# Queueing the tail of a normalisation behind later matmuls in a four-layer trunk

## Chip, cores and metric

The kernel runs on 8 cores of one Trainium2 chip. Each core takes one prompt of 2,048 tokens and 16 of the 128 one-token samples, holds no state in common with the others and runs the whole trunk. The metric is the device time in microseconds (us) of the slowest core.

## What is computed

Four layers, each a mixer and a SwiGLU feed-forward network (FFN), on rows of 1,024 numbers. Even layers mix by pooling over 2, 4, 8 and 16 tokens, odd layers by a gated MLP that mixes chunks of 128 tokens.

```
for i in range(DEPTH):
    sh1, sc1, g1, sh2, sc2, g2 = _adaln(c, w_ada[i], b_ada[i])
    h = _rmsnorm(x, norm_mix[i]) * (1 + sc1) + sh1
    out = _pool_mixer(h, ...) if i % 2 == 0 else _gmlp_mixer(h, ...)
    x = x + g1 * out
    h = _rmsnorm(x, norm_ffn[i]) * (1 + sc2) + sh2
    ff = (jax.nn.silu(h @ ffn_w_gate[i]) * (h @ ffn_w_up[i])) @ ffn_w_down[i]
    x = x + g2 * ff
return _rmsnorm(x, norm_final), ...
```

## The kernel before

The residual `xT` and the normalised input `hT` stay in SBUF, feature-major, as 8 chunks of 128 features. Tokens are cut into five blocks: SB (the 16 samples) and b0 to b3 (512 prompt tokens each), always worked in the order SB, b0, b1, b2, b3 (`ORDER`). The program is a list of operations for each engine in program order; waits follow from which buffers an operation reads and writes. An engine never passes a waiting instruction, so the order in which the Python code records operations is the order on each engine.

A normalisation has two halves, both cut into nine pieces c = -1, 0 .. 7:

- `norm_a`: piece -1 reserves a PSUM bank and squares chunk 0 on ScalarE (ACT) into one of three `sq` buffers. Piece c is a matmul of that square with a matrix of ones (`sq,ones_m`), and then the square of chunk c+1.
- `norm_b`: piece -1 turns the sum into `rstd` with Ln and Exp on ACT. Piece c is a multiplication on VectorE (DVE, `tmp<-xT,Amod,rstd`), then an ACT pass that writes `hT` of chunk c.

In a layer's first normalisation the halves are called n1a and n1b, in its second n2a and n2b.

`pipeline` runs stages in steps. A stage handles block `order[step - offset]`; norm halves are co-stages of a host stage, with later offsets, and one piece of each is recorded after each of the host's eight output chunks. In the last steps the host has no block left, but its co-stages have. Then `pipeline` records all nine pieces of each at once. These are the orphans. For one host and its two co-stages there are two orphan steps: in the first, the a-half of b3 and the b-half of b2, interleaved (18 pieces); in the second, the b-half of b3 (9 pieces).

That happens at eight places, two in each layer:

- n1, whose host is the previous layer's last `make_down` stage (in layer 0 the load of x): the two orphan steps come ahead of the mixer's blocks b1 and b2, in `zpool` (pooling layers 0 and 2) or `v_stage` (gMLP layers 1 and 3). Each works through four tiles of 128 tokens a block. A `zpool` tile is 8 matmuls of 256 columns (`zA`), a copy on ACT and one on DVE, then 16 matmuls (`zB`) and two copies on DVE for the tile before. A `v_stage` tile (`vA`) is 32 matmuls of 256 columns, LayerNorm statistics on DVE (L806 to L810), Ln and Exp on ACT, one operation on DVE, an ACT pass into `arena`; then `vB` of two tiles before, 8 matmuls and 8 DVE operations into `wk`.
- n2, whose host is the mixer's output projection (`outp`): the orphan steps come after the pipeline's last block, ahead of `gate_up` of the FFN.

`gate_up` takes weight tiles t in turn, two columns each. For one column it goes through the five blocks: 8 gate matmuls and 8 up matmuls over the eight chunks of `hT`, Silu on ACT out of the gate's bank into an `sq` buffer, a product on DVE into `wk`. Matmuls are recorded by a helper at L346, transposes at L349, ACT operations at L357 and L360, DVE operations at L363, L366, L370, L372 and L376, weight loads (issued from POOL) at L331 and L338.

Of the kernel before, what the change touches and what calls it, by code (L numbers as in the profile page):

```python
# [169 lines left out]
def build_program(cfg):  # L170
# [221 lines left out]
        ACT(out, in_, AF.Ln, r=list(r) + [bONES], w=w, bias=epsc[0:npart, :], scale=1.0)  # L392
        ACT(out, out, AF.Exp, r=w, w=w, scale=-0.5)

    def pipeline(items, order, per_step=None):
        n = len(order)
        max_off = 0
        for it in items:
            max_off = max(max_off, it[1])
            if len(it) > 2:  # L400
                for _, co_off in it[2]:
                    max_off = max(max_off, co_off)
        for step in range(n + max_off):
            if per_step is not None:
                per_step()
            for it in items:
                fn, off = it[0], it[1]
                jj = step - off
                has_fn = 0 <= jj < n
                if len(it) > 2:  # L410
                    act = [(cf, order[step - co]) for cf, co in it[2] if 0 <= step - co < n]

                    def co(c, act=act):
                        for cf, bb in act:
                            cf(bb, c)
                    if has_fn:
                        fn(order[jj], co if act else None)
                    elif act:
                        for c in range(-1, 8):
                            co(c)  # L420
                elif has_fn:
                    fn(order[jj])

# [235 lines left out]
    def make_pool(i):  # L659
# [63 lines left out]
        def zpool(b):  # L723
            if b == SB:
                s, gv = get_w()
                bk = alloc_bank()
                for tile in range(2):
                    if HPRE:
                        hsrc, hbufs = hbuf[tile], hb[tile]
                    else:  # L730
                        DMA("sync", R1[0:120, :], sp[j, 8 * tile:8 * tile + 8].rearrange("b t d -> (b t) d"), "hist",
                            w=[bR1])
                        hsrc, hbufs = R1, [bR1]
                    for c in range(8):
                        wi = c // 2
                        mm(ps[:, bk, c * 16 + 8 * tile:c * 16 + 8 * tile + 8], hsrc[0:120, c * 128:(c + 1) * 128],
                           sel[0:120, wi * 8:(wi + 1) * 8], True, True, r=hbufs + [bCST], w=[PSB[bk]])
                for c in range(8):
                    w = WINDOWS[c // 2]
                    TS(t16[:, c, :], hs32[:, c, :], (1.0 / w - 1.0), None, ALU.mult, None, r=[bHS32], w=[bT16])  # L740
                    STT(pl16[:, c, :], ps[:, bk, c * 16:(c + 1) * 16], 1.0 / w, t16[:, c, :],
                        ALU.mult, ALU.add, r=[PSB[bk], bT16], w=[bPL16])
                tok_major_out(hs32, bHS32, lambda stage: (nps[j, :, PB - 1, :], stage[0:16, :]), R1, [bR1], "out_ns")
                bk = alloc_bank()
                for g in range(4):
                    for oc in range(2):
                        ch = 2 * g + oc
                        for k in range(2):
                            mm(ps[:, bk, ch * 16:(ch + 1) * 16], gv[:, g, k, oc * 128:(oc + 1) * 128],
                               pl16[:, 2 * g + k, :], k == 0, k == 1, r=[SLOT[s], bPL16], w=[PSB[bk]])  # L750
                VCOPY(wk[:, :, SEQ:SEQ + NS], ps[:, bk, 0:128].rearrange("p (c n) -> p c n", c=8),
                      r=[PSB[bk]], w=[WK[c][SB] for c in range(8)])
            else:
                for tt in range(4 * b, 4 * b + 4):
                    zi = zA(tt)
                    if gst["pend"] is not None:
                        zB(*gst["pend"])
                    gst["pend"] = (tt, zi, gst["prev"])
                    gst["prev"] = zi
                if b == NPB - 1:  # L760
                    zB(*gst["pend"])
                    gst["pend"] = None
                    tok_major_out(hlast, bHLAST, lambda stage: (npp[j, :, :], stage[1:16, :]), R1, [bR1], "out_np")
            gst["done"] += 1
            if gst["done"] == NB:
                wrel(gst["slot"])
# [50 lines left out]
    def make_gmlp(i):  # L817
# [58 lines left out]
        def v_stage(b):  # L876
            if b == SB:
                return
            for tt in range(4 * b, 4 * b + 4):
                vq = vA(tt)  # L880
                gs["pend"].append((tt, vq))
                if len(gs["pend"]) > 2:
                    vB(*gs["pend"].pop(0))

        def v_flush():
            while gs["pend"]:
                vB(*gs["pend"].pop(0))
            vq = vA(NTT)
            vB(NTT, vq)
            for s, _ in gs["vs"]:  # L890
                wrel(s)
# [22 lines left out]
    def make_ffn(i):  # L914
# [3 lines left out]
        def gate_up(grp):  # L918
            for ti, t in enumerate(grp):
                sg, gvw = wget_cols(ffn_w_gate[i], t * 256)  # L920
                su, uvw = wget_cols(ffn_w_up[i], t * 256)
                for fc in range(2):
                    wc = 2 * ti + fc
                    for b in ORDER:
                        col0, n = blocks[b]
# [10 lines left out]
                        TT(wk[:, wc, col0:col0 + n], ps[:, bu, 0:n], sq[:, q, 0:n], ALU.mult,  # L936
                           r=[PSB[bu], SQ[q]], w=[WK[wc][b]])
                wrel(sg)
                wrel(su)
                if ada_allow(i + 1):  # L940
# [75 lines left out]
    for i in range(DEPTH):  # L1016
# [9 lines left out]

        if pool_layer:
            zpool, outp = make_pool(i)
            pipeline([(prev_stage, 0, [(n1a, 1), (n1b, 2)]), (zpool, 3), (outp, 4, [(n2a, 5), (n2b, 6)])],
                     ORDER, per_step=step_pop)  # L1030
        else:
            gmlp_prep(i)
            v_stage, v_flush, u_phase, outp = make_gmlp(i)
            pipeline([(prev_stage, 0, [(n1a, 1), (n1b, 2)]), (v_stage, 3)], ORDER, per_step=step_pop)
            v_flush()
            u_phase()
            pipeline([(outp, 0, [(n2a, 1), (n2b, 2)])], ORDER, per_step=step_pop)
        ada_need(i, 5)
        if i == 0:
            for j in range(NPOOL):  # L1040
# [83 lines left out]
```

How the kernel before makes its waits and increments, by code:

```python
                def body(engine, e=e):  # L122
                    waited = {}
                    nwait = 0
                    for i, o in enumerate(self.ops[e]):
                        for t in o.deps:
                            if t[0] == "e":
                                name = "E_" + t[1]
                                val = cum[t[1]][t[2]]
                            else:
                                name = "D_" + t[1]
                                val = t[2] if t[2] is not None else self.dmacnt[t[1]]
                            if waited.get(name, 0) < val:
                                engine.wait_ge(sems[name], val)
                                waited[name] = val
                                nwait += 1
                        ins = o.fn(engine)
                        if o.dma is not None:
                            ins.then_inc(sems["D_" + o.dma], 16)
                        elif sig[e][i]:
                            ins.then_inc(sems["E_" + e], 1)
                    if e == "sync":
                        for sname in final_waits:
                            if sname in self.dmacnt:
                                engine.wait_ge(sems["D_" + sname], self.dmacnt[sname])
                    stats[e] = (len(self.ops[e]), nwait)
```

## Time and profile before

| what | value |
|---|---|
| median of 7 runs | 2992.81 us (2991.18 to 3274.76) |
| the profiled execution | 2990.77 us, its slowest core's span 2989.2 us |
| PE matmul busy | 2692.8 us, 90% of the span |
| VectorE busy | 1263.4 us, 42% |
| ScalarE busy | 737.5 us, 25% |
| mean granted TensorE clock, core 7 | 0.946 |
| chain that ended last | PE 83%, DVE 6%, issue 4%, ACT 4%, DMA 3% |

A matmul runs on PE and its weight load on PEld beside it. Times in the trace count from the span's start on core 7, the slowest. In a timeline an `[idle]` mark says how long the engine had stood still and which operation released it; `x5` merges five instructions, so the length is that of all five. A PE clock of 1.00 is 2.4 GHz and 0.50 is 1.2 GHz.

### The profile page before, as it was taken

How to read it: one execution, taken by the hardware profiler on the slowest of the kernel's cores; microseconds unless marked ns; L12 is line 12 of the kernel's file. 1: busy time of each engine (PE TensorE's matmuls, PEld its weight loads, DVE VectorE, ACT ScalarE, POOL GpSimd, SP SyncE). 2: the span in 40 equal slices, each digit the busy share in tenths (PEclk: the TensorE clock that was granted, in tenths of full speed). 3: DMA queues.
4: the chain of work that ended last, by engine and by line, in shares of the span. 5: the costliest groups of instructions: out<-in, count | busy, mean ns of one | idle time of the engine just before them, and what ended most of it. 6: DMA issues, size and time to landing. Idle time of an engine off the chain costs nothing.

```text
span 2989.2 us, 47796 instructions; the slowest of 8 cores (2974.9 to 2989.2 us)
## 1 busy us (share of the span) xinstructions
PE 2692.8 (90%) x16951; PEld 1367.1 (46%) x16951; DVE 1263.4 (42%) x2764; ACT 737.5 (25%) x1396; POOL 226.6 (8%) x273
## 2 busy tenths in 40 slices
PE   1568999999878999999988899999987989999997
PEld 1344444444464444444444344444455434444443
DVE  1366233232674533324277524233467451413246
ACT  0445211101540431010144510101253061010122
POOL 2001101101001000101000000101000000000000
PEclk9778999999989999999998999999998999999996
DMA  9627435445205334443520352735412222132202
GB/s 160 134 32 115 64 57 64 60 61 71 36 1 72 43 43 72 61 61 54 74 37 9 45 83 29 92 57 64 57 22 30 29 29 43 15 57 29 36 2 113
DMA packets 247872, 165.55 MB, mean 55 GB/s; under 512 B 5267, under 2 KB 230987, under 8 KB 247610
## 3 DMA queue, kind: packets, MB, share of 16 engines
q0 software_dynamic: 238928, 137.77, 35.2%
q1 hardware_dynamic: 8714, 24.72, 2.5%
q8 instruction: 143, 2.34, 0.3%
q14 instruction: 87, 0.71, 0.1%
HBM read 291.39 MB, written 10.67 MB: 101 GB/s over the span
## 4 chain that ended last, share of the span: by engine, by line
PE 83%; DVE 6%; issue 4%; ACT 4%; DMA 3%; DVEq 0%; SPq 0%; ACTq 0%; POOL 0%; POOLq 0%
PE ps L346 80%; PE ps L349 2%; DMA arena<-xp 1%; DMA wsl<-w_ada 1%; DVE tmp L376 1%; ACT sq L357 1%; DVE wk L376 1%; ACT hT L357 1%; ACT rstd L357 1%; DVE xT L376 1%; DVE small L808 1%; DVE small L806 0%; DMA arena<-cc 0%; ACT small L357 0%; ACT arena L357 0%
## 5 line engine op out<-in xcount | busy, mean ns | idle before, releaser
L346 PE MATMUL ps<-hT,wsl 128*128 128x512 bf16 (+1 forms) x7680 | 1381.3, 339 | 0.0
L346 PEld LDWEIGHTS ps<-hT,wsl 128*128 128x128 bf16 x7680 | 639.8, 98 | 724.7 <-issue 13.6
L346 PE MATMUL ps<-wk,wsl 128*128 128x512 bf16 (+1 forms) x4800 | 907.1, 341 | 15.5 <-DVE t16b L366 10.5
L366 DVE TENSOR_TENSOR wk<-ps,sq 128x512 bf16<-128x512 f32 (+1 forms) x440 | 253.5, 586 | 964.1 <-PE ps L346 952.7
L346 PEld LDWEIGHTS ps<-wk,wsl 128*128 128x128 bf16 x4800 | 400.3, 98 | 461.3 <-issue 35.1
L357 ACT ACTIVATE sq<-ps 128x512 bf16<-128x512 f32 (+1 forms) x440 | 225.5, 514 | 1489.0 <-PE ps L346 1484.7
L376 DVE SCALAR_TENSOR_TENSOR xT<-ps,mod,xT 128x512 f32<-128x512 f32 x512 | 383.0, 750 | 352.3 <-PE ps L346 348.4
L357 ACT ACTIVATE sq<-xT 128x512 bf16<-128x512 f32 (+1 forms) x360 | 191.9, 538 | 273.4 <-DVE xT L366 162.5
L346 PE MATMUL ps<-sq,ones_m 128*128 128x512 bf16 (+1 forms) x360 | 137.9, 386 | 88.9 <-ACT sq L357 86.5
L357 ACT ACTIVATE hT<-tmp,mod 128x512 bf16<-128x512 f32 x256 | 180.1, 717 | 113.7 <-DVE tmp L376 113.3
L376 DVE SCALAR_TENSOR_TENSOR tmp<-xT,Amod,rstd 128x512 f32<-128x512 f32 x256 | 184.1, 745 | 51.8 <-ACT rstd L357 41.9
L346 PE MATMUL ps<-wsl,hT 128*128 128x256 bf16 (+1 forms) x1344 | 173.1, 289 | 17.2 <-DVE wk L376 16.4
L346 PEld LDWEIGHTS ps<-wsl,hT 128*128 128x128 bf16 (+1 forms) x1344 | 135.2, 103 | 43.3 <-issue 20.3
L331 POOL DMA_DIRECT2D wsl<-w_ada x96 | 84.6, 889 | 876.1 <-PE ps L346 857.9
L346 PEld LDWEIGHTS ps<-sq,ones_m 128*128 128x128 bf16 x360 | 36.5, 101 | 171.8 <-issue 148.8
L331 POOL DMA_DIRECT2D wsl<-ffn_w_gate x44 | 38.7, 879 | 844.7 <-PE ps L346 844.7
L349 PE MATMUL ps<-cstt,arena 128*128 128x128 f32 (+2 forms) x179 | 33.8, 348 | 63.9 <-DMA arena<-xp 32.3
L346 PE MATMUL ps<-scT,wsl 128*128 128x17 bf16 x1536 | 49.1, 172 | 40.9 <-DMA wsl<-w_ada 38.2
L366 DVE TENSOR_TENSOR wk<-ps,wk 128x512 bf16<-128x512 f32 (+1 forms) x80 | 45.8, 585 | 65.5 <-PE ps L346 65.5
L346 PEld LDWEIGHTS ps<-scT,wsl 128*128 128x128 bf16 x1536 | 47.7, 97 | 52.9 <-issue 42.0
L376 DVE SCALAR_TENSOR_TENSOR wk<-ps,colv,arena 128x128 bf16<-128x128 f32 x256 | 68.5, 341 | 0.0
L370 DVE TENSOR_SCALAR mod<-ps,colv 128x17 f32<-128x17 f32 x192 | 44.1, 232 | 53.3 <-PE ps L346 39.2
(74 smaller groups left out, 832.9 us busy)
## 6 DMA issues: line engine op xcount, KB each, us to landing
wsl<-w_ada POOLq DMA_DIRECT2D x96, 512.0 KB, 10.9
wsl<-ffn_w_gate POOLq DMA_DIRECT2D x44, 512.0 KB, 7.2
wsl<-ffn_w_up POOLq DMA_DIRECT2D x44, 512.0 KB, 8.2
wsl<-ffn_w_down POOLq DMA_DIRECT2D x44, 512.0 KB, 7.6
arena<-xp SPq DMA_DIRECT2D x16, 512.0 KB, 7.4
wsl<-gmlp_w_in POOLq DMA_DIRECT2D x16, 512.0 KB, 8.5
yp<-arena SPq DMA_DIRECT2D x16, 512.0 KB, 2.6
wsl<-pool_w_out POOLq DMA_DIRECT2D x8, 512.0 KB, 22.0
```

Of the source, the lines that this page charges most:

```text
L331: P.op("gpsimd", lambda e: e.dma_start(out=dst, in_=src), w=[SLOT[s]], dma="w%d" % s)
L346: P.op("tensor", lambda e: e.matmul(out, lhsT, rhs, start=start, stop=stop), r=r, w=w)
L349: P.op("tensor", lambda e: e.transpose(out, in_, idn), r=r, w=w)
L357: P.op("scalar", lambda e: e.activation(out=out, in_=in_, func=func, **kw), r=r, w=w)
L366: P.op("vector", lambda e: e.tensor_tensor(out=out, in0=in0, in1=in1, op=op), r=r, w=w)
L370: P.op("vector", lambda e: e.tensor_scalar(out=out, in0=in0, scalar1=s1, scalar2=None, op0=op0), r=r, w=w)
L376: P.op("vector", lambda e: e.scalar_tensor_tensor(out=out, in0=in0, scalar=scalar, in1=in1, op0=op0, op1=op1), r=r, w=w)
L808: P.op("vector", lambda e: e.bn_stats(out=small[0:npart, o + 6:o + 12], in_=ps[0:npart, bk + 1, :]), r=[PSB[bk + 1]], w=[bsm])
```

## The change

With `defer=True`, `pipeline` no longer records orphans on the spot. It puts each piece, in the same order, at the end of a list `orphan_q`; pieces of n1b and n2b carry the tag ("h", block). Later stages take pieces from the front: `orphan_pop(5)` after each tile of `zpool` and `v_stage`, `orphan_pop(4)` after each block of `gate_up`'s columns. Before a stage reads block b of `hT`, `orphan_need("h", b)` records everything up to the last piece with that tag. `orphan_flush` empties the list in `v_flush` and after each weight tile of `gate_up`. The final normalisation's pipeline is unchanged. No operation is added or removed.

```
@@ -392,14 +392,31 @@
         ACT(out, in_, AF.Ln, r=list(r) + [bONES], w=w, bias=epsc[0:npart, :], scale=1.0)
         ACT(out, out, AF.Exp, r=w, w=w, scale=-0.5)
 
-    def pipeline(items, order, per_step=None):
+    orphan_q = []
+
+    def orphan_need(tag, b):
+        last = -1
+        for idx, (tg, _) in enumerate(orphan_q):
+            if tg == (tag, b):
+                last = idx
+        for _ in range(last + 1):
+            orphan_q.pop(0)[1]()
+
+    def orphan_pop(k):
+        for _ in range(min(k, len(orphan_q))):
+            orphan_q.pop(0)[1]()
+
+    def orphan_flush():
+        orphan_pop(len(orphan_q))
+
+    def pipeline(items, order, per_step=None, defer=False):
         n = len(order)
         max_off = 0
         for it in items:
             max_off = max(max_off, it[1])
             if len(it) > 2:
-                for _, co_off in it[2]:
-                    max_off = max(max_off, co_off)
+                for cs in it[2]:
+                    max_off = max(max_off, cs[1])
         for step in range(n + max_off):
             if per_step is not None:
                 per_step()
@@ -408,16 +425,23 @@
                 jj = step - off
                 has_fn = 0 <= jj < n
                 if len(it) > 2:
-                    act = [(cf, order[step - co]) for cf, co in it[2] if 0 <= step - co < n]
+                    act = [(cs[0], order[step - cs[1]], cs[2] if len(cs) > 2 else None)
+                           for cs in it[2] if 0 <= step - cs[1] < n]
 
                     def co(c, act=act):
-                        for cf, bb in act:
+                        for cf, bb, _ in act:
                             cf(bb, c)
                     if has_fn:
                         fn(order[jj], co if act else None)
                     elif act:
-                        for c in range(-1, 8):
-                            co(c)
+                        if defer:
+                            for c in range(-1, 8):
+                                for cf, bb, tag in act:
+                                    orphan_q.append(((tag, bb) if tag else None,
+                                                     (lambda cf=cf, bb=bb, c=c: cf(bb, c))))
+                        else:
+                            for c in range(-1, 8):
+                                co(c)
                 elif has_fn:
                     fn(order[jj])
 
@@ -751,12 +775,14 @@
                 VCOPY(wk[:, :, SEQ:SEQ + NS], ps[:, bk, 0:128].rearrange("p (c n) -> p c n", c=8),
                       r=[PSB[bk]], w=[WK[c][SB] for c in range(8)])
             else:
+                orphan_need("h", b)
                 for tt in range(4 * b, 4 * b + 4):
                     zi = zA(tt)
                     if gst["pend"] is not None:
                         zB(*gst["pend"])
                     gst["pend"] = (tt, zi, gst["prev"])
                     gst["prev"] = zi
+                    orphan_pop(5)
                 if b == NPB - 1:
                     zB(*gst["pend"])
                     gst["pend"] = None
@@ -876,13 +902,16 @@
         def v_stage(b):
             if b == SB:
                 return
+            orphan_need("h", b)
             for tt in range(4 * b, 4 * b + 4):
                 vq = vA(tt)
                 gs["pend"].append((tt, vq))
                 if len(gs["pend"]) > 2:
                     vB(*gs["pend"].pop(0))
+                orphan_pop(5)
 
         def v_flush():
+            orphan_flush()
             while gs["pend"]:
                 vB(*gs["pend"].pop(0))
             vq = vA(NTT)
@@ -922,6 +951,7 @@
                 for fc in range(2):
                     wc = 2 * ti + fc
                     for b in ORDER:
+                        orphan_need("h", b)
                         col0, n = blocks[b]
                         bg = alloc_bank()
                         for k in range(8):
@@ -935,6 +965,8 @@
                         ACT(sq[:, q, 0:n], ps[:, bg, 0:n], AF.Silu, r=[PSB[bg]], w=[SQ[q]])
                         TT(wk[:, wc, col0:col0 + n], ps[:, bu, 0:n], sq[:, q, 0:n], ALU.mult,
                            r=[PSB[bu], SQ[q]], w=[WK[wc][b]])
+                        orphan_pop(4)
+                orphan_flush()
                 wrel(sg)
                 wrel(su)
                 if ada_allow(i + 1):
@@ -1026,15 +1058,16 @@
 
         if pool_layer:
             zpool, outp = make_pool(i)
-            pipeline([(prev_stage, 0, [(n1a, 1), (n1b, 2)]), (zpool, 3), (outp, 4, [(n2a, 5), (n2b, 6)])],
-                     ORDER, per_step=step_pop)
+            pipeline([(prev_stage, 0, [(n1a, 1), (n1b, 2, "h")]), (zpool, 3), (outp, 4, [(n2a, 5), (n2b, 6, "h")])],
+                     ORDER, per_step=step_pop, defer=True)
         else:
             gmlp_prep(i)
             v_stage, v_flush, u_phase, outp = make_gmlp(i)
-            pipeline([(prev_stage, 0, [(n1a, 1), (n1b, 2)]), (v_stage, 3)], ORDER, per_step=step_pop)
+            pipeline([(prev_stage, 0, [(n1a, 1), (n1b, 2, "h")]), (v_stage, 3)], ORDER, per_step=step_pop,
+                     defer=True)
             v_flush()
             u_phase()
-            pipeline([(outp, 0, [(n2a, 1), (n2b, 2)])], ORDER, per_step=step_pop)
+            pipeline([(outp, 0, [(n2a, 1), (n2b, 2, "h")])], ORDER, per_step=step_pop, defer=True)
         ada_need(i, 5)
         if i == 0:
             for j in range(NPOOL):
```

## Rows read from the trace of the kernel before

**Rows 1.** Waits of PE over the whole span: total us, times, longest.

```profile
PE ps L346 <- ACT sq L357: 86.5, 82, 5.4
```

**Rows 2.** Windows, layer 1's tail: PE, PEld, DVE, ACT, POOL busy, PE clock, DMA share, GB/s.

```profile
1040.90:1053.30 12.40, 4.29 (x9) 0.93 (x9) 7.08 (x10) 10.59 (x19) 0.87 (x1) 0.68 0.52 68
```

**Rows 3.** Timeline of layer 1, end of the mixer's output projection and first FFN columns.

```profile
1038.83 1.89 PE L346 MATMUL ps<-wk,wsl 128*128 128x512 bf16 x8
...
1040.55 0.38 PE L346 MATMUL ps<-sq,ones_m 128*128 128x512 bf16 x1
...
1042.33 0.72 ACT L357 ACTIVATE hT<-tmp,mod 128x512 bf16<-128x512 f32 x1 [1.22 <-DVE tmp L376]
...
1043.47 0.67 ACT L357 ACTIVATE rstd<-ps,epsc 128x512 f32<-128x512 f32 x1
...
1044.23 0.63 ACT L357 ACTIVATE rstd<-rstd 128x512 f32<-128x512 f32 x1
...
1045.03 3.56 DVE L376 SCALAR_TENSOR_TENSOR tmp<-xT,Amod,rstd 128x512 f32<-128x512 f32 x5 [2.80 <-ACT rstd L357]
...
1045.88 0.72 ACT L357 ACTIVATE hT<-tmp,mod 128x512 bf16<-128x512 f32 x1 [0.50 <-DVE tmp L376]
...
1049.91 0.61 ACT L357 ACTIVATE sq<-xT 128x512 bf16<-128x512 f32 x1
...
1050.42 0.71 ACT L357 ACTIVATE hT<-tmp,mod 128x512 bf16<-128x512 f32 x1
...
1050.66 0.59 PE L346 MATMUL ps<-sq,ones_m 128*128 128x512 bf16 x1 [0.55 <-ACT sq L357]
...
1051.04 0.61 ACT L357 ACTIVATE sq<-xT 128x512 bf16<-128x512 f32 x1
...
1061.70 1.28 ACT L357 ACT_TABLE_LOAD   x1
...
1062.99 1.16 ACT L357 ACTIVATE sq<-ps 128x16 bf16<-128x16 f32 x3
...
1070.48 0.69 DVE L366 TENSOR_TENSOR wk<-ps,sq 128x512 bf16<-128x512 f32 x1 [2.76 <-PE ps L346]
```

**Rows 4.** Windows (columns as rows 2) and PE's timeline: the clock after idle stretches.

```profile
1053.30:1059.30 6.00, 6.00 (x31) 2.48 (x30) 3.83 (x6) 4.89 (x9) 0.00 (x0) 0.53 0.00 0
...
1351.78 10.59 PE L346 MATMUL ps<-wk,wsl 128*128 128x16 bf16 x54 [2.95 <-DVE mod L370]
...
1352.00:1356.00 4.00, 4.00 (x23) 1.58 (x20) 2.50 (x15) 0.00 (x0) 0.00 (x0) 0.57 1.44 196
```

**Rows 5.** Timeline of VectorE and PE in layer 1's v stage.

```profile
821.12 2.15 DVE L376 SCALAR_TENSOR_TENSOR wk<-ps,colv,arena 128x128 bf16<-128x128 f32 x8
...
842.72 0.68 DVE L806 BATCH_NORM_STATS2 small<-ps 128x6 f32<-128x512 f32 x1
...
842.77 3.66 PE L346 MATMUL ps<-wsl,hT 128*128 128x256 bf16 x32
...
845.43 2.15 DVE L376 SCALAR_TENSOR_TENSOR wk<-ps,colv,arena 128x128 bf16<-128x128 f32 x8
...
863.15 0.69 DVE L806 BATCH_NORM_STATS2 small<-ps 128x6 f32<-128x512 f32 x1
```

**Rows 6.** Windows of layer 2's pooling stage, columns as rows 2.

```profile
1566.60:1578.70 12.10, 3.87 (x9) 0.91 (x9) 7.95 (x21) 7.38 (x13) 0.00 (x0) 0.54 0.15 21
...
1578.70:1586.40 7.70, 7.57 (x98) 6.55 (x98) 5.64 (x10) 3.41 (x9) 0.00 (x0) 0.84 0.01 2
...
1600.40:1615.70 15.30, 8.90 (x98) 7.49 (x97) 12.45 (x19) 9.41 (x22) 0.00 (x0) 0.67 0.01 2
```

**Rows 7.** Groups by form, POOL's timeline and DMA issues: table loads, one weight's issue, landing.

```profile
L357 ACT ACT_TABLE_LOAD x10 | 12.8, 1283 | 29.5 <-PE ps L349 23.4 <-PE ps L346 6.0
...
1033.49 0.87 POOL L331 DMA_DIRECT2D wsl<-ffn_w_up  x1 [3.00 <-PE ps L346]
...
wsl<-ffn_w_up POOLq DMA_DIRECT2D x44, 512.0 KB, 8.2
```

More of the change, by code:

```diff
@@ L393, in rsqrt_act, with orphan_need, orphan_pop, orphan_flush @@
         ACT(out, out, AF.Exp, r=w, w=w, scale=-0.5)
-    def pipeline(items, order, per_step=None):
+    orphan_q = []
+    def orphan_need(tag, b):
+        last = -1
+        for idx, (tg, _) in enumerate(orphan_q):
+            if tg == (tag, b):
+                last = idx
+        for _ in range(last + 1):
+            orphan_q.pop(0)[1]()
+    def orphan_pop(k):
+        for _ in range(min(k, len(orphan_q))):
+            orphan_q.pop(0)[1]()
+    def orphan_flush():
+        orphan_pop(len(orphan_q))
+    def pipeline(items, order, per_step=None, defer=False):
         n = len(order)
@@ L400, in pipeline @@
             if len(it) > 2:
-                for _, co_off in it[2]:
-                    max_off = max(max_off, co_off)
+                for cs in it[2]:
+                    max_off = max(max_off, cs[1])
         for step in range(n + max_off):
@@ L410, in pipeline @@
                 if len(it) > 2:
-                    act = [(cf, order[step - co]) for cf, co in it[2] if 0 <= step - co < n]
+                    act = [(cs[0], order[step - cs[1]], cs[2] if len(cs) > 2 else None)
+                           for cs in it[2] if 0 <= step - cs[1] < n]
                     def co(c, act=act):
-                        for cf, bb in act:
+                        for cf, bb, _ in act:
                             cf(bb, c)
@@ L418, in pipeline @@
                     elif act:
-                        for c in range(-1, 8):
-                            co(c)
+                        if defer:
+                            for c in range(-1, 8):
+                                for cf, bb, tag in act:
+                                    orphan_q.append(((tag, bb) if tag else None,
+                                                     (lambda cf=cf, bb=bb, c=c: cf(bb, c))))
+                        else:
+                            for c in range(-1, 8):
+                                co(c)
                 elif has_fn:
@@ L753, in zpool @@
             else:
+                orphan_need("h", b)
                 for tt in range(4 * b, 4 * b + 4):
@@ L759, in zpool @@
                     gst["prev"] = zi
+                    orphan_pop(5)
                 if b == NPB - 1:
@@ L878, in v_stage @@
                 return
+            orphan_need("h", b)
             for tt in range(4 * b, 4 * b + 4):
@@ L883, in v_stage @@
                     vB(*gs["pend"].pop(0))
+                orphan_pop(5)
         def v_flush():
+            orphan_flush()
             while gs["pend"]:
@@ L924, in gate_up @@
                     for b in ORDER:
+                        orphan_need("h", b)
                         col0, n = blocks[b]
@@ L937, in gate_up @@
                            r=[PSB[bu], SQ[q]], w=[WK[wc][b]])
+                        orphan_pop(4)
+                orphan_flush()
                 wrel(sg)
@@ L1028, in build_program @@
             zpool, outp = make_pool(i)
-            pipeline([(prev_stage, 0, [(n1a, 1), (n1b, 2)]), (zpool, 3), (outp, 4, [(n2a, 5), (n2b, 6)])],
-                     ORDER, per_step=step_pop)
+            pipeline([(prev_stage, 0, [(n1a, 1), (n1b, 2, "h")]), (zpool, 3), (outp, 4, [(n2a, 5), (n2b, 6, "h")])],
+                     ORDER, per_step=step_pop, defer=True)
         else:
@@ L1033, in build_program @@
             v_stage, v_flush, u_phase, outp = make_gmlp(i)
-            pipeline([(prev_stage, 0, [(n1a, 1), (n1b, 2)]), (v_stage, 3)], ORDER, per_step=step_pop)
+            pipeline([(prev_stage, 0, [(n1a, 1), (n1b, 2, "h")]), (v_stage, 3)], ORDER, per_step=step_pop,
+                     defer=True)
             v_flush()
             u_phase()
-            pipeline([(outp, 0, [(n2a, 1), (n2b, 2)])], ORDER, per_step=step_pop)
+            pipeline([(outp, 0, [(n2a, 1), (n2b, 2, "h")])], ORDER, per_step=step_pop, defer=True)
         ada_need(i, 5)
```

## The prediction

> **What bounds the kernel now.** I read PE's waits first: its largest total, 86.5 us, is on the squares of a normalisation [rows 1]. The windows then show where: between the last matmul of layer 1's output projection and its first gate matmul lie 12.4 us in which ScalarE is busy for 10.59 and PE waits [rows 2]. This repeats in all four layers. The timeline gives the cause: orphan squares and `hT` passes alternate on ScalarE, 1.13 us a pair, and each ones-matmul waits for its square [rows 3]. The clock rows show what comes after: PE's clock has fallen, and over the first 6 us of gate matmuls its mean is 0.53 [rows 4].
>
> What is to be had at such a place: PE stops at 1040.9, and the first column's last product starts at 1070.48 (its matmuls end at 1070.3), so 29.4 us. Warm and without waits it would be 0.9 (SB) + 8 groups of 1.73 + 8 ones-matmuls of 0.22, some 16.5. At most 12.9 us a layer, 52 in all.
>
> **Durations**, from starts in [rows 3]. Eight matmuls of 512 columns: 1.73 (1038.83 to 1040.55). ScalarE goes on after a square in 0.51, after an `hT` pass in 0.63, after Ln in 0.77, after Exp in 0.53, after a table load in 1.29, after a Silu in 0.55 (three in 1.16, one short). A square releases its ones-matmul 0.75 after its start; Exp releases VectorE after 0.80; VectorE's products follow at 0.70 (five in 3.56), and each releases `hT` after 0.85.
>
> **n2: the orphans moved into the first gate/up column.** By the pop counts, four pieces come after SB, four after b0 and four after b1; the need at b2 forces the other six; four of n2b(b3) come after b2 and the need at b3 forces five. So each b-half still has to be finished before the block that reads it, and what changes is what stands between. No DMA moves: n2b's look at the modulation table finds it complete, and the weights of the first column come from POOL's queue, which passes nothing. PE asks for the up weights 12 us earlier, but they were issued at 1033.49 and land in 8.2, at 1041.7 [rows 7]: under 1 us late, behind a longer wait.
>
> New are table loads. Now Ln and Exp of both blocks come before the first Silu, with one load between [rows 3]. After the change ScalarE's order is Silu(SB), Ln/Exp(b2), Silu(b0), Silu(b1), Silu(b2), Ln/Exp(b3), Silu(b3): five loads a layer, not one. The present ten are one at each change between Silu and Ln [rows 7]; I expect 26.
>
> I walk layer 1 with warm PE, in us of the trace less 1000:
> - ScalarE is busy until 42.96 (`hT` at 1042.33). Load; Silu(SB) 44.25; square 0 at 44.35; load; Ln 46.16; Exp 46.93; square 1 at 47.46; `hT`0 at 48.55 (its product starts at 47.7). PE idles from 41.9 to the first ones-matmul at 45.1.
> - b0's matmuls take 45.3 to 48.8. Load at 49.2; Silu(b0) 50.5; square 2 at 51.05, so ones-matmul 2 runs at 51.8: PE idles 2.8.
> - b1 takes 52.0 to 55.5. Square 4 at 55.1 is in time. VectorE's product of b1 is at 55.7 and goes ahead of product 3 at 56.3; `hT`3 57.15, square 5 57.8, `hT`4 58.3, and then in turn square 6 at 58.9, square 7 at 60.1, `hT`7 at 61.2. Ones-matmul 5 waits until 58.5, 7 until 60.8.
> - b2's gate ends at 62.8, since its last matmul needs `hT`7 (61.95); up ends at 64.5. Silu(b2) 63.0, load, Ln 64.8, Exp 65.6, the eight products of b3 from 66.35 to 71.25, the last `hT` done at 72.7.
> - b3's gate ends at 73.05, its up at 74.8, the product starts at 75.0.
>
> Against 1070.48 that is **+4.5 us**. SB, b0 and b1 begin up to 9 us earlier, and ScalarE's chain, made longer, gives all of it back at b2 and b3.
>
> Clock: a wait of 2.95 us among small matmuls was followed by 4 us at 0.57 [rows 4], which lose 4 x 0.43 = 1.7. The old idle of 12.4 costs 6 x 0.47 = 2.8 by the same reckoning, contained in 1070.48. The walk has four idle stretches (3.2, 2.8, 4.8 broken by three ones-matmuls, 8). Bounds: none or all four fall, 0 or 6.8; I take two, as 2.8 and 4.8 are nearest to the 2.95 that fell and the others overlap waiting anyway: 3.4. So +7.9 a layer, **+31.6** in four.
>
> **n1 in the gMLP layers.** VectorE sets the pace: a tile runs from its statistics at 842.72 to the end of eight products at 847.5, 4.8 us, of which PE has 3.5 to 3.7 [rows 5]. Orphan products cost VectorE the same wherever they stand. But each pop of five holds up to two ones-matmuls, and the second waits for a square behind an `hT` behind an orphan product behind the tile's eight products. The next tile's 32 matmuls are queued behind it on PE, and VectorE waits for them. From one tile's second statistics to the next: 4.05 to the end of the products, 0.8 for product and release, 0.63 for `hT`, 0.75 for the square's release, 0.22, then 3.5 of matmuls and 0.2: 10.15. Tile 4 (rstd first, nothing yet squared) gives 9.75, tiles 5 and 6 10.15 each, tile 7 (three pieces) 6.15: 36.2. Before, from 823.2 (the products of 821.12) to 863.15 were 39.95, of which 6.1 was the second orphan step, n1b(b3); so 33.85. **+2.3.** The second step has no matmul: 5.4 of products and 0.75 for rstd, as now. PE now idles some 5.5 us in each of three tiles; at 1.7 a fall, none to three, I take two: +5.7 a layer, **+11.4** in two.
>
> **n1 in the pooling layers.** First step and b1's tiles took 12.1 + 7.7 us, with VectorE busy 13.6 [rows 6]; so at most 6.2 can be had. Walked the same way (pops of five with copies of 0.6 between), the output projection of b0 starts 2.4 earlier. The second step took 15.3 with VectorE busy 12.45; the work is the same, the pause between is what goes: 1.8. Of 4.2 I take off one clock fall, 1.7: **-2.5** a layer, **-5.0** in two (from -8.4 to -1.6).
>
> **Against the page.** The load's row is 1.28 us, and Silu starts 0.01 after it [rows 3]. The Trainium skill (ScalarE: Activation LUTs, "What ACT_TABLE_LOAD costs" and "Table sets: the hidden batching unit") speaks against this change: calls should be batched by table set, and a switch is put at 1283 ns of load and 1380 ns of drain, 2.66 us. By that the sum would be 2.66 for each of sixteen added switches, 43 us of ScalarE; the trace agrees with the load and shows no pause behind it.
>
> **Sum.** 31.6 + 11.4 - 5.0 = +38.0 on the profiled execution's 2990.8: 3028.8. The median of the runs is 2.0 above that execution, so **3031 us**. With no clock fall: 4 x 4.5 + 2 x 2.3 - 8.4 = +14.2, 3007. With all: 45.2 + 14.8 - 1.6 = +58.4, 3051.
>
> **Rivals.**
> - Faster (chance 0.13). The queue does hide the tail: ScalarE and VectorE run far enough ahead that `hT`7 of b2 is there when b1's up ends. It decides at one point: 55.5 against my 61.95. For it: VectorE stands free for 2.76 us before the product at 1070.48 [rows 3]. Against: the popped products and `hT` passes stand behind Silu and product of the block just computed. If half of 12.9 is had: -25.8, with -8.4 and +4.6: 2963.
> - No difference (0.10). The added loads fall into ScalarE's pauses. Three of them stand in my chain (before Ln(b2), Silu(b0), Ln(b3)), for 3.9 of the 4.5. Without: 4 x 0.6 + 4.6 - 8.4 = -1.4, 2991. It decides whether ScalarE has nothing else due when a load comes; after the first and third it has.
> - Slower by dearer switches (0.07): each takes twice its row, 2.6, so three more times 1.3 in each layer's chain, +15.6: 3047. This is the drain of the Trainium skill's page named above, as a mechanism here.
> - Slower by the clock (0.12): each new idle stretch lets PE fall; 3051, more if one of them lasts.
> - The forecast (0.58); its own range is 3007 to 3052.
>
> From these: faster by over 0.2% (6 us, about what a measurement of this kernel can tell from no change) 0.16, within it 0.07, slower 0.77. The range: from 2988 (leaving out the fast rival) to 3052 (leaving out half of the last slow one).
>
> **What the new profile would show.** Right: 26 table loads; PE's first gate matmul of layer 1 about 0 to 1 us after the output projection, then idle ahead of b2's gate and most of 8 us ahead of b3's; PE's single long wait on squares gone, many shorter waits on `hT` and squares instead; `v_stage` tiles of about 10 us in b1. Wrong, if b2's gate follows b1's up without a gap, or ten loads remain, or tiles of `v_stage` keep 4.8 us.

## The result, and the profile after

The changed kernel takes 3058.21 us (median; 3056.28 to 3061.27) against 2992.39 for the kernel before: 1.0223 times as long, 95% interval 1.0209 to 1.0237. By this ratio it is 66.7 us slower, beyond the forecast of 3031 and beyond the upper end of its range, 3052. In some executions the cores of one half of the chip run at a lower granted clock; the ratios here and below leave such executions out, so a ratio can differ from the quotient of two medians.

The waits of PE over the changed kernel's span (total us, times, longest):

```profile
PE ps L346 <- ACT sq L357: 92.9, 57, 6.0
...
PE ps L346 <- ACT hT L357: 25.0, 16, 4.6
```

Its group of table loads (busy us, mean ns of one, idle before):

```profile
L357 ACT ACT_TABLE_LOAD x26 | 33.4, 1283 | 32.9 <-PE ps L349 23.4 <-PE ps L346 9.2
```

The waits on squares have become fewer (57, not 82) and longer, their sum has grown from 86.5 [rows 1] to 92.9, and waits on `hT` of 25.0 us have come on top. The loads are 26, as expected, against ten [rows 7].

**n2, layer 1.** The timeline of the changed kernel, from the ones-matmul behind the output projection to b3's product:

```profile
1067.92 0.38 PE L346 MATMUL ps<-sq,ones_m 128*128 128x512 bf16 x1
...
1070.44 1.28 ACT L357 ACT_TABLE_LOAD   x1
1071.73 0.18 ACT L357 ACTIVATE sq<-ps 128x16 bf16<-128x16 f32 x1
...
1072.45 1.28 ACT L357 ACT_TABLE_LOAD   x1
...
1072.68 0.59 PE L346 MATMUL ps<-sq,ones_m 128*128 128x512 bf16 x1 [4.00 <-ACT sq L357]
...
1073.06 5.09 PE L346 MATMUL ps<-hT,wsl 128*128 128x512 bf16 x16
...
1076.91 1.28 ACT L357 ACT_TABLE_LOAD   x1
...
1079.47 0.38 PE L346 MATMUL ps<-sq,ones_m 128*128 128x512 bf16 x1 [1.10 <-ACT sq L357]
...
1079.68 3.61 PE L346 MATMUL ps<-hT,wsl 128*128 128x512 bf16 x16
...
1086.30 0.58 PE L346 MATMUL ps<-sq,ones_m 128*128 128x512 bf16 x1 [2.57 <-ACT sq L357]
...
1088.94 5.67 PE L346 MATMUL ps<-hT,wsl 128*128 128x512 bf16 x16
...
1093.33 1.28 ACT L357 ACT_TABLE_LOAD   x1
...
1098.03 0.38 PE L346 MATMUL ps<-hT,wsl 128*128 128x512 bf16 x1 [3.41 <-ACT hT L357]
...
1106.73 0.77 DVE L366 TENSOR_TENSOR wk<-ps,sq 128x512 bf16<-128x512 f32 x2 [5.13 <-PE ps L346]
```

From that ones-matmul to the product are 38.81 us; in the kernel before, 1040.55 to 1070.48 [rows 3], 29.93. So +8.9 in this layer. Four loads stand ahead of work that PE waits for: the first ahead of the square for which PE waits 4.00, the second ahead of b2's Ln, the third ahead of b0's Silu and the square behind it (1.10), the fourth ahead of b3's Ln and `hT` (3.41). Of the groups of 16 matmuls, b0's and b2's take 5.09 and 5.67 where b1's takes 3.61: they ran partly or mostly at half clock. b3's up matmuls ran at half clock throughout (a window of them, columns as rows 2):

```profile
1103.00:1106.60 3.60, 3.60 (x17) 1.36 (x16) 0.00 (x0) 1.88 (x2) 0.00 (x0) 0.50 0.02 5
```

**n1, layer 1's v stage.** PE's timeline of the changed kernel, the groups of tiles 5 to 8:

```profile
842.49 6.03 PE L346 MATMUL ps<-wsl,hT 128*128 128x256 bf16 x32
...
855.56 6.31 PE L346 MATMUL ps<-wsl,hT 128*128 128x256 bf16 x32
...
868.64 4.92 PE L346 MATMUL ps<-wsl,hT 128*128 128x256 bf16 x32
...
879.44 0.37 PE L346 MATMUL ps<-wsl,hT 128*128 128x256 bf16 x1 [4.56 <-ACT hT L357]
880.10 5.21 PE L346 MATMUL ps<-wsl,hT 128*128 128x256 bf16 x25 [0.29 <-ACT hT L357]
```

VectorE's second statistics of tiles 4 and 8 there:

```profile
836.26 0.70 DVE L834 BATCH_NORM_STATS2 small<-ps 128x6 f32<-128x512 f32 x1
...
885.48 0.70 DVE L834 BATCH_NORM_STATS2 small<-ps 128x6 f32<-128x512 f32 x1 [2.50 <-PE ps L346]
```

And a window of it (columns as rows 2):

```profile
840.00:850.00 10.00, 7.65 (x43) 5.06 (x43) 2.69 (x6) 3.11 (x6) 0.00 (x0) 0.63 0.00 0
```

From tile 4's second statistics to tile 8's are 49.2 us, where the working of the prediction has 36.2. Two things are to be seen: no group of 32 matmuls behind the popped pieces runs in the 3.66 us of [rows 5] (the granted clock of the window has a mean of 0.63, between the levels of 1.2 and 2.4 GHz), and tile 8, the first of b2, stops after six matmuls for 4.56 us, waiting for `hT`.

**n1, layer 2's pooling stage.** PE's timeline of the changed kernel, ahead of the output projection's b0 and b1:

```profile
1606.29 0.55 PE L346 MATMUL ps<-wk,wsl 128*128 128x16 bf16 x16 [0.25 <-DVE t16b L366]
...
1626.74 3.00 PE L346 MATMUL ps<-wk,wsl 128*128 128x512 bf16 x8
...
1642.23 1.03 PE L346 MATMUL ps<-wsl,hT 128*128 128x256 bf16 x8
...
1655.58 2.91 PE L346 MATMUL ps<-wk,wsl 128*128 128x512 bf16 x8 [0.38 <-ACT rstd L357]
```

The first stretch, counted from 0.53 us behind that 16-column group as in [rows 6] (where it was 12.1 + 7.7), takes 19.9: nothing was gained. The second takes 13.35, not 15.3. The projection's first eight matmuls then take 3.00 and 2.91; warm it is 1.89 [rows 3].

### The profile page after: what moved, and what is told of

Same layout as the page of the kernel before. It is cut to its first block, busy times and chain, and to the rows that moved or that the text cites. A ratio compares the mean times of both kernels' runs of the same rounds, so it can differ in the third digit from the quotient of the medians.

```text
span 3059.7 us, 47724 instructions; the slowest of 8 cores (3040.4 to 3059.7 us)
## 1 busy us (share of the span) xinstructions
PE 2728.2 (89%) x16951; PEld 1377.1 (45%) x16951; DVE 1261.9 (41%) x2764; ACT 761.8 (25%) x1412; POOL 226.9 (7%) x273
## 4 chain that ended last, share of the span: by engine, by line
PE 80%; DVE 7%; ACT 5%; issue 4%; DMA 3%; DVEq 0%; SPq 0%; ACTq 0%; POOL 0%; POOLq 0%
PE ps L346 78%; PE ps L349 2%; DVE tmp L376 2%; DMA wsl<-w_ada 1%; DMA arena<-xp 1%; DVE wk L376 1%; ACT sq L357 1%; ACT hT L357 1%; ACT rstd L357 1%; DVE small L834 1%; ACT L357 1%; DVE xT L376 1%; ACT small L357 1%; DMA arena<-cc 0%; DVE small L832 0%
## 5 line engine op out<-in xcount | busy, mean ns | idle before, releaser
L346 PE MATMUL ps<-hT,wsl 128*128 128x512 bf16 (+1 forms) x7680 | 1405.6, 341 | 16.8 <-ACT hT L357 15.3
L346 PE MATMUL ps<-wk,wsl 128*128 128x512 bf16 (+1 forms) x4800 | 914.0, 342 | 17.1 <-DVE t16b L366 10.7
L346 PE MATMUL ps<-sq,ones_m 128*128 128x512 bf16 (+1 forms) x360 | 133.0, 373 | 102.9 <-ACT sq L357 92.9
L346 PE MATMUL ps<-wsl,hT 128*128 128x256 bf16 (+1 forms) x1344 | 187.7, 304 | 26.8 <-DVE wk L376 14.3
L346 PEld LDWEIGHTS ps<-wsl,hT 128*128 128x128 bf16 (+1 forms) x1344 | 141.9, 108 | 63.1 <-issue 32.9
L349 PE MATMUL ps<-cstt,arena 128*128 128x128 f32 (+2 forms) x179 | 34.1, 352 | 61.3 <-DMA arena<-xp 30.2
```

The source lines that it names most:

```text
L346: P.op("tensor", lambda e: e.matmul(out, lhsT, rhs, start=start, stop=stop), r=r, w=w)
L349: P.op("tensor", lambda e: e.transpose(out, in_, idn), r=r, w=w)
```

## The experiments

My theory: the n2 term of the prediction is about right, the pooling term is lost to the clock, and the gMLP term is the one that is mis-sized, because tile 8 waits for pieces that the queue had not yet let out and because every group of matmuls in b1 runs at half clock. The rivals are that the table loads cost more than their row, or that the excess lies somewhere else. Each ratio below is against the kernel before on the same chip; a difference in us is the ratio times 2992.4.

**The parts alone.** In three kernels `pipeline` puts only one host's orphans into the queue, and records the others in place, as before:

```diff
-                        if defer:
+                        if defer and it[0] in defer:
```

n2 alone (`defer=(outp,)` in all layers).

> Only the orphans of the second norm are queued (they go into the first gate/up column); those of the first norm are recorded on the spot, as before. Theory: the two kinds of place cost separately, and the trace of the changed kernel puts 8.3 to 8.9 us on each of four gate/up columns: 34.8 us, so 3027 us (3023 to 3031), and the stretch from the output projection's end to the next column's start stays at 52 to 53.5 us. Rival: the places are not independent (one clock state carried through), and without the first norm's queue the second norm's costs shrink: under 3015.

Measured 3029.96, ratio 1.0121 (1.0101 to 1.0141): +36.2 us (30.2 to 42.2).

gMLP n1 alone (`defer=(prev_stage,)` in layers 1 and 3).

> Only the first norm's orphans of the two gMLP layers are queued, into the v stage. Theory: +15 and +13 us in the two v stages by the trace of the changed kernel, nothing elsewhere: 3020 us (3016 to 3025). My prediction had priced this at 11.4 in all, 3004. Rival: part of it came from upstream delays, and it falls to that price.

Measured 3021.2, ratio 1.0089 (1.0066 to 1.0111): +26.6 (19.7 to 33.2). The prediction's 11.4 is outside the interval.

Pooling n1 alone (`defer=(prev_stage,)` in layers 0 and 2).

> Only the n1 orphans of the two pooling layers are queued; n2 and the gMLP n1 keep the order of before. Prediction's term: -5.0 us in all (2987.4 if the kernel before runs at 2992.4). Theory from the changed kernel's trace: what the shorter steps give is lost again, because b1's tiles and the output projection of b0 and b1 run at half clock after the new short waits: +0.7 and +1.5 us, together about +2 us, so 2994 to 2996.

Measured 2989.85, ratio 0.999 (0.9974 to 1.0005): -3.0 (-7.8 to +1.5). The interval holds the prediction's -5.0 and ends just below the +2 that I expected later. PE's timeline of this kernel shows where the first step's gain goes:

```profile
1563.66 0.55 PE L346 MATMUL ps<-wk,wsl 128*128 128x16 bf16 x16 [0.25 <-DVE t16b L366]
...
1582.76 1.89 PE L346 MATMUL ps<-wk,wsl 128*128 128x512 bf16 x8
...
1586.44 0.17 PE L346 MATMUL ps<-sq,ones_m 128*128 128x16 bf16 x1 [1.79 <-ACT sq L357]
```

The output projection of b0 starts 1.2 us sooner (19.1 behind the 16-column group; in the kernel before 0.53 + 12.1 + 7.7 = 20.3), and its first ones-matmul, for the norm of SB, then waits 1.79 us for its square.

The three parts sum to +59.8 of 66.7; the 6.9 left are no more than the intervals of the three add up to. Some 2.7 of them lie in layer 2's mixer, from the last product of layer 1's FFN to the end of the output projection: it is 1.5 us longer than before in the changed kernel and 1.2 shorter with the pooling part alone. The rest is not placed.

**The table loads.** `AF.Identity` stands for `AF.Silu` in the FFN of both kernels (the gate is then not Silu, and the loads between Silu and Ln fall away):

```diff
-                        ACT(sq[:, q, 0:n], ps[:, bg, 0:n], AF.Silu, r=[PSB[bg]], w=[SQ[q]])
+                        ACT(sq[:, q, 0:n], ps[:, bg, 0:n], AF.Identity, r=[PSB[bg]], w=[SQ[q]])
```

In the changed kernel:

> The changed kernel with Identity in place of Silu in the FFN, so that its output lacks the Silu; ScalarE never has to change its table between the pieces. Theory: three added loads stand in each layer's chain, 3.9 us a layer: 3058 - 16 = 3042 (3036 to 3047). Rival A: loads fall into waits and cost nothing, 3058. Rival B: a switch costs twice its row, 3025.

In the kernel before:

> The kernel before with the same Identity in place of Silu, as the base for the other one. Its one load a layer at the first Silu stands while PE works through b0 and b1: no difference, 2992 (2989 to 2994). Rival: 1.3 us a load, 5 us in four layers, 2987.

Measured 3041.08 (ratio 1.0149, 1.0119 to 1.0178) and 2993.98 (ratio 1.0, 0.9988 to 1.0011).
The loads cost nothing before. Of the changed kernel's 26, 24 are gone. In the changed kernel they are worth 17.1 us by the medians, 22 by the ratios (some 12 to 32); the prediction had three loads a layer on the chain, 15.6. The four of the rows above are 5.1 a layer and 20.5 in all, and layer 1's first column ends 5.4 us sooner without them; the other layers' end 3.3 to 3.8 sooner. Between a load's start and the Silu behind it lie 1.29 us (1070.44 and 1071.73 above).

The Trainium skill (ScalarE: Activation LUTs, "What ACT_TABLE_LOAD costs") puts 1.38 us of drain beside each load; by that page, as an estimate, the four switches of each layer would be 43 us. No pause of that kind stands in these rows, and 43 lies above the measured interval. The rule in the page's section "Table sets: the hidden batching unit", to do all of one table set before switching, agrees with the runs: 26 loads cost time here, and the order written by hand below keeps ten and gains.

**The gMLP part, two suspects.** Six pieces behind each tile of b1, so that all eighteen are out before tile 7:

```diff
-                orphan_pop(5)
+                orphan_pop(6)
```

> The gMLP n1 part alone (3021.2 by itself), with six pieces instead of five recorded behind each tile of b1, so that all eighteen are out before tile 7 and tile 8 no longer stands right behind the last hT of b2. Theory A (tile 8's wait of 4.56 us for hT of b2 is the largest missed item): the period before tile 8 falls from 11.7 to about 6, the three before it grow by about 1 us each, so 3 to 4.5 us less per layer: 3012 to 3015. Theory B (the half clock is all of it, the wait only overlaps it): 3020 to 3022, no difference.

Matmuls whose result nobody reads, so that PE doesn't stand idle:

```diff
+    def fill(k):
+        p0 = state["bank"]
+        bz = alloc_bank()
+        state["bank"] = p0
+        for _ in range(k):
+            mm(ps[:, bz, 0:512], ones_m[:, :], hT[:, 0, 16:528], True, True, r=[bONES, H[0][0]], w=[PSB[bz]])
...
+                if orphan_q:
+                    fill(14)
                 orphan_pop(5)
```

> The gMLP n1 part alone (3021.2 by itself), with 14 matmuls of 512 columns, whose result nobody reads, recorded behind each tile of b1 ahead of its pieces, so that PE is not idle there. They take 3.1 us at full clock, less than the 5 to 7 us of waits that they stand in. Theory (the groups of 32 matmuls ran at 4.9 to 6.3 us instead of 3.66 because of the clock): up to 1.5 us a tile is regained, 8 tiles: 3008 to 3013. Rival (the clock has no part, the waits alone make the period): 3021, or more by what the added matmuls delay.

Both edits at once:

> Both edits on the gMLP n1 part at once: six pieces behind each tile of b1, and 14 matmuls that nobody reads ahead of them. Theory (the wait for hT of b2 and the half clock are two separate losses that make up what the prediction left out): the two gains of some 13 us each add up, 2992 to 2996, no difference from before. Rival (each edit heals the same loss): 3002 to 3005, as with either alone.

Measured: six pieces 3002.63, ratio 1.0044 (1.0029 to 1.0058), +13.2; filled 3004.02, 1.0049 (1.0034 to 1.0064), +14.7; both 3005.13, 1.003 (1.0019 to 1.0042), +9.0. So each takes away about half of the part's 26.6, and both together, by the time of the run, little more. VectorE's second statistics of layer 1's tiles 4 and 8, in the part alone:

```profile
826.28 0.70 DVE L834 BATCH_NORM_STATS2 small<-ps 128x6 f32<-128x512 f32 x1
...
874.28 0.70 DVE L834 BATCH_NORM_STATS2 small<-ps 128x6 f32<-128x512 f32 x1 [2.43 <-PE ps L346]
```

With six pieces:

```profile
822.15 0.70 DVE L834 BATCH_NORM_STATS2 small<-ps 128x6 f32<-128x512 f32 x1
...
863.19 0.70 DVE L834 BATCH_NORM_STATS2 small<-ps 128x6 f32<-128x512 f32 x1
```

Filled (here tiles 5 and 7 too):

```profile
823.24 0.70 DVE L841 BATCH_NORM_STATS2 small<-ps 128x6 f32<-128x512 f32 x1
835.09 0.70 DVE L841 BATCH_NORM_STATS2 small<-ps 128x6 f32<-128x512 f32 x1 [1.12 <-PE ps L346]
...
855.63 0.70 DVE L841 BATCH_NORM_STATS2 small<-ps 128x6 f32<-128x512 f32 x1 [1.12 <-PE ps L346]
...
865.06 0.70 DVE L841 BATCH_NORM_STATS2 small<-ps 128x6 f32<-128x512 f32 x1 [1.12 <-PE ps L346]
```

With both:

```profile
825.15 0.70 DVE L841 BATCH_NORM_STATS2 small<-ps 128x6 f32<-128x512 f32 x1
...
862.33 0.70 DVE L841 BATCH_NORM_STATS2 small<-ps 128x6 f32<-128x512 f32 x1
```

In the stage itself the stretch goes from 48.0 to 41.0, 41.8 and 37.2. Six pieces save 7.0, the filling 6.2, both 10.8, so they overlap by 2.4, and most of each is its own. Layer 3's stretch does the same (48.2, then 41.6, 41.5 and 37.0). The stage goes with my theory, the time with the rival. Six pieces saved more than the 3 to 4.5 that I expected, because the sixth piece did not lengthen the three periods before. Neither edit shortens tile 4's period, 11.85 in the filled kernel where 9.75 was walked: tile 5's group still takes 5.30 us there, at a granted clock of 0.68. From tile 6 on the filled kernel's clock is at its full level (a window, columns as rows 2):

```profile
840.00:850.00 10.00, 7.93 (x57) 5.16 (x57) 5.60 (x15) 5.15 (x9) 0.00 (x0) 1.00 0.00 0
```

PE's groups of tiles 5 and 6 in it:

```profile
829.62 5.30 PE L346 MATMUL ps<-wsl,hT 128*128 128x256 bf16 x32
...
841.53 3.65 PE L346 MATMUL ps<-wsl,hT 128*128 128x256 bf16 x32
```

That both together don't show it in full in the time has a cause elsewhere in that kernel: in its profiled execution PE pauses for 6.59 us in layer 2, in the second of the FFN's three down projections, where no orphan is near:

```profile
1997.92 56.66 PE L346 MATMUL ps<-wk,wsl 128*128 128x512 bf16 x252 [6.59 <-issue]
```

The profile shows nothing that PE waited for ("issue"). The two gMLP mixers alone are 3.2 and 1.3 us longer than before, 4.5 in all, just short of the interval's lower end of 5.7; with this pause the measured +9.0 is in reach. All eight cores pause at this place in that execution, for 2.47 to 6.59 us, and none does in the kernel before. On each of them PE goes on 1.3 to 1.5 us after a packet of a DMA queue that the profile calls "instruction" has landed. That points to the loading of the program; no run tests it, and whether the pause is there in each execution I can't tell from one profile. The changed kernel has such a pause too, 1.09 to 1.64 us in layer 1's FFN on six cores; that FFN takes 3.2 to 3.5 us longer on them than on the two without.

**n2, filled in the same way**: 12 matmuls ahead of the first ones-matmul, 5, 4, 8, 5, 5 ahead of those that wait later, 22 ahead of b3's gate.

```diff
+                                    def piece(cf=cf, bb=bb, c=c, tag=tag):
+                                        if tag is None:
+                                            fill(FILLS.get(c, 0))
+                                        cf(bb, c)
...
+                        if b == NPB - 1 and orphan_q:
+                            fill(22)
                         orphan_need("h", b)
```

> The n2 part alone (3030.0 by itself), with matmuls of 512 columns, whose result nobody reads, ahead of the ones-matmuls that wait and 22 of them ahead of b3's gate, 61 in all per layer, so that PE is not idle in the first gate/up column. Theory (two clock falls a layer, 3.4 us, are part of the +8.7): 3014 to 3020. Rival (ScalarE's chain alone makes the +8.7, the clock nothing): 3030 or more.

Measured 3019.33, ratio 1.0102 (1.0087 to 1.0116), +30.5, where n2 alone had +36.2; the intervals overlap, so the rows have to tell them apart. PE's ones-matmul and b2's group in layer 1:

```profile
1048.58 0.38 PE L346 MATMUL ps<-sq,ones_m 128*128 128x512 bf16 x1
...
1069.76 3.62 PE L346 MATMUL ps<-hT,wsl 128*128 128x512 bf16 x16
```

VectorE's product of b3:

```profile
1084.09 0.77 DVE L366 TENSOR_TENSOR wk<-ps,sq 128x512 bf16<-128x512 f32 x2 [3.41 <-ACT sq L357]
```

35.51 us: 3.3 less than the 38.81 of the changed kernel, and b2's group takes 3.62. In layers 0, 2 and 3 the column's last product ends 1.1, 2.9 and 2.5 us sooner, counted from the output projection's last matmul. Over the kernel before 35.51 - 29.93 = 5.6 are left, but those 29.93 have a clock loss of their own in them. Over the kernel before filled in the same way, 27.14 (below), they are 8.4. So nearly all of this layer's +8.9 is the order that the queue makes: its clock loss, 3.3, takes the place of one of 2.8.

**Two ways to a faster kernel.** The kernel before, unmoved, with three such matmuls ahead of each orphan ones-matmul but the first, at n1 and n2 alike:

```diff
                         for c in range(-1, 8):
+                            if ones and c >= 1:
+                                fill(3)
                             co(c)
```

> The kernel before, with three matmuls of 512 columns, whose result nobody reads, ahead of each ones-matmul of the orphan steps except the first, nothing moved. If the fall of PE's clock behind the old wait of 12.4 us costs 2.8 us per layer at n2 and something like it at n1: 2978 to 2983. Rival (the fall costs nothing, or the added matmuls delay the ones-matmuls as much): 2990 to 2996.

And n2 overlapped in an order written by hand (cut; `pairs(k)` records k squares with their `hT` passes, `hold` keeps a PSUM bank):

```diff
+            g[SB], u[SB] = hold(half(gvw, sg, fc, SB)), hold(half(uvw, su, fc, SB))
+            pairs(1)
+            g[0] = hold(half(gvw, sg, fc, 0))
+            pairs(2)
...
+            u[1] = hold(half(uvw, su, fc, 1))
+            orphan_pop(1)
+            for b in (SB, 0, 1):
+                q[b] = silu(g[b], b)
```

> n2 alone is moved into the first gate/up column, but not by a queue: the squares, ones-matmuls and hT passes stand between the halves of SB, b0 and b1 on PE; on ScalarE all of them and Ln and Exp of b3 stand ahead of the first Silu, so there is one table load per layer as before; the Silus of SB, b0 and b1 follow Exp (their PSUM banks are held until then), and VectorE's products of b0 and b1 follow the eight products of b3. If the loss lies in the order on ScalarE and not in the overlap itself: squares and hT are through at about 10 us after the output projection, Ln and Exp at 11.7, b3's hT at 18.7, the last product at 21 to 22 instead of 29.4: 7 to 8 us less per layer than before, 2960 to 2965; with clock falls behind short waits 2968 to 2975. Rival (the chain of ScalarE can't be covered whatever the order): 2988 to 2995 or more.

Measured: filled 2974.93, ratio 0.9941 (0.9925 to 0.9957), -17.7, more than I had expected; by hand 2978.21, ratio 0.9953 (0.9938 to 0.9967), -14.1. Layer 1 of the filled one, the ones-matmul on PE:

```profile
1036.23 0.38 PE L346 MATMUL ps<-sq,ones_m 128*128 128x512 bf16 x1
```

A window of its tail (columns as rows 2):

```profile
1050.00:1055.00 5.00, 5.00 (x25) 2.25 (x23) 3.86 (x6) 3.89 (x7) 0.00 (x0) 1.00 0.01 3
```

Its product of b3 on VectorE:

```profile
1063.37 0.77 DVE L366 TENSOR_TENSOR wk<-ps,sq 128x512 bf16<-128x512 f32 x2 [2.05 <-PE ps L346]
```

27.14 us against 29.93: 2.8 in layer 1, as [rows 4] had it (6 x 0.47), and the clock in the tail's second half is 1.00, where the tail had 0.68 [rows 2] and the stretch behind it 0.53. Counted as above, the column's last product ends 1.6, 2.8, 2.8 and 2.0 us sooner in the four layers, 9.2 of the 17.7. At n1 the first orphan step of the two gMLP layers is shorter by 2.3 and 2.5: from tile 3's second statistics to tile 4's are 17.2 us, where they were 19.5 and 19.7. The rest is not traced. The timeline of the hand-written order, the same ends with ScalarE's rows between:

```profile
1038.92 0.38 PE L346 MATMUL ps<-sq,ones_m 128*128 128x512 bf16 x1
...
1053.69 1.28 ACT L357 ACT_TABLE_LOAD   x1
...
1056.22 5.36 ACT L357 ACTIVATE hT<-tmp,mod 128x512 bf16<-128x512 f32 x8
...
1065.15 0.77 DVE L366 TENSOR_TENSOR wk<-ps,sq 128x512 bf16<-128x512 f32 x2 [2.29 <-PE ps L346]
```

26.23 us, 3.7 less than before, where I had expected 7 to 8: Silu and its load still stand ahead of b3's `hT`, which ends at 1061.6, not the 18.7 after the projection that I had worked out but 22.7 behind that ones-matmul. Half the gain that I saw in the order is there; the rival (nothing to be had) falls.

Last, both ideas together, with Silu behind `hT`:

```diff
+            for c in range(8):
+                orphan_pop(1)
+                mms(g[3], gvw, sg, 3, range(c, c + 1))
+                if c < 7:
+                    fill(1)
...
+            u[3] = hold(half(uvw, su, fc, 3))
+            for b in range(4):
+                q[b] = silu(g[b], b)
```

> n2 in the first gate/up column in a hand-written order: b0, b1, b2, b3, SB; the matmuls of b2's gate stand between the last ones-matmuls; all Silus and the one table load follow the last hT of b3; one matmul that nobody reads between each two of b3's gate. n1 as in the kernel before, with the three matmuls that nobody reads ahead of each orphan ones-matmul. If ScalarE's row of squares and hT passes, Ln, Exp and the eight hT of b3 (20 to 21 us behind the output projection) is what remains of the tail: 1.5 to 2 us less per layer than the hand-written order with Silu ahead of hT (2978.2), and 5 to 8 us less by the clock at n1: 2961 to 2967. Rival (the Silus, now late, hold PSUM banks and stall the next column by as much): 2970 to 2975.

Measured 2973.82, ratio 0.9931 (0.9904 to 0.9959), -20.6. This is faster than the kernel before, not as much as expected, and its interval doesn't part it from the two above. The time lies in the rival's range. PE's timeline in layer 1:

```profile
1038.35 0.38 PE L346 MATMUL ps<-sq,ones_m 128*128 128x512 bf16 x1
...
1062.66 3.55 PE L346 MATMUL ps<-hT,wsl 128*128 128x16 bf16 x36 [0.41 <-DVE wk L366]
```

The products on VectorE:

```profile
1061.83 2.64 DVE L366 TENSOR_TENSOR wk<-ps,sq 128x512 bf16<-128x512 f32 x6 [2.83 <-ACT sq L357]
```

The column's products are done 26.1 us behind the ones-matmul, 0.9 sooner than by the order above (1065.15 + 0.77, 27.0 behind its own; the last product of each row is the next column's). PE now waits 0.41 us for a bank. That is a little of the rival's cause; what keeps the rest of the expected gain away is not shown.

## Why the prediction was wrong

The direction and the mechanism were right: overlap is there, and ScalarE's order and the clock give back more than it brings. The size was not, and one term carries about half of the miss. Against +38.0 stand +66.7, 28.7 more: 15.2 of them in the gMLP layers, 4.6 at n2, 2.0 in the pooling layers, 6.9 in none of the parts alone.

- **n2, +31.6: right in size, in part by luck.** +36.2 alone (30.2 to 42.2), 8.9 in layer 1 against 7.9. There the walk's 4.5 was 5.6 and the clock's 3.4 was 3.3. But of the two falls that the prediction chose only one came, behind the broken wait of 4.8: b2's (5.67). The wait of 2.8 was 1.10, and b1 ran at full clock behind it; b3's up matmuls were slowed instead (0.50). b0's were slowed too (5.09), at no cost: from the first ones-matmul to the third are 6.79 us, and 6.89 with n2 filled, where b0's group takes 3.61. The prediction counted three loads on the chain; its own walk has four, with the one ahead of SB's Silu, and so have the rows. They were 17 to 22 in all, where it had 15.6. PE's waits came where they were expected, ahead of the first ones-matmul (4.00) and of b3's gate. The 3.41 there are what the walk gives from the end of b2's up, 64.5, to b3's first `hT`; the rest of its "most of 8" are PE's shorter waits for one `hT` after the other.
- **n1 in the gMLP layers, +11.4: the step that failed.** It measured +26.6. The periods of tiles 4 to 7, walked as 9.75, 10.15, 10.15 and 6.15, are 11.9, 12.8, 11.6 and 11.7 in the part alone. The failing words are "tile 7 (three pieces) 6.15" and "at 1.7 a fall, none to three, I take two". Warm, tiles 5 and 6 keep the walked pace: in the filled kernel they take 20.5 together (835.09 to 855.63), where 2 x 10.15 was walked. But the period from tile 7 to 8 is 9.4 there (855.63 to 865.06) and 11.7 in the changed kernel: b2's last two products come out of the queue only behind tile 7, and on VectorE they stand behind tile 7's eight, so tile 8, the first reader of `hT`, waits. I let tile 8 run at once, although I had walked exactly this need for b2 in the gate/up column. The 5.5 us of tile 7 over its walk are the largest single item, and popping six ends them (4.8). And all four groups were slowed, not two of them: those of tiles 5, 6 and 7 by 2.4, 2.7 and 1.3 us in the rows above, and tile 8's too. The filling healed all of them but tile 5's; so tile 4's period stays 2.1 us over its walk there, of which the slow group is 1.6; the rest stays open.
- **n1 in the pooling layers, -5.0: not settled.** Alone -3.0 (-7.8 to +1.5). The second step's gain came as walked (1.8; it was 2.0). Of the first step's 2.4 some 1.2 came, and a wait of 1.79 on the square of SB, not in the walk, followed it. Beside the other parts the trace shows no gain in the first step.
- **Against the rivals.** That the queue hides the tail is excluded by n2 alone; that the loads are free, by the kernel without Silu; that each load costs twice its row, by the rows without a pause. The clock rival named a cause that is real, and not its size: it counted 1.7 us for a fall and three tiles at most, and no bound of the range had a wait on `hT` in it.

## What to carry to other kernels

Work that is put into a queue behind later stages has to be walked to its first reader in every place where it is put, not only in the one that looks dearest: here one pop count left the last pieces one tile too late, and popping six instead of five took away half of that part's cost. Where interleaved work makes an engine change its table more often (26 loads here, ten before), gather one kind of function before the other; the overlap then gained, where the queue lost. And before moving work out of a wait, see whether the wait or the clock behind it costs more: three matmuls that nobody reads ahead of each waiting one, with nothing moved, gave 0.6%.

## What the runs showed of the hardware

PE's clock fell here behind waits that were short and broken up: b2's group ran in 5.67 us, not 3.6, at a granted clock of 0.63, behind waits of 2.57, 0.55 and 0.55 us with ones-matmuls between them. Matmuls without use inside such waits held the clock at its full level in most places (1.00 in the windows of both filled kernels), not in all (0.68 in tile 5's group), and in the kernel before they gained 0.6%. And a kernel can lose 2.47 to 6.59 us, by core, in a stage that no edit touched, in a pause for which the profile shows no releaser.
